# Mixer gates and up-projections in token-major chunks, with mixed values transposed afterwards and part of y's norm scaled on GpSimd

**Trace summary.** The page is one execution under the profiler, slowest core; times in us unless marked ns, Lnnn a source line. Parts: engine busy times, 40 slices in busy tenths (PEclk is TensorE's granted clock), DMA queues, the critical chain, the costliest instruction groups (busy, mean ns, idle before and its releaser), DMA issues.

```text
span 1486.5 us, 18111 instructions
## 1 busy us (share of the span) xinstructions
PE 1358.8 (91%) x6713; PEld 980.8 (66%) x6713; DVE 1064.0 (72%) x2115; ACT 678.8 (46%) x1246; POOL 298.0 (20%) x260
## 2 busy tenths in 40 slices
PE   9999999999999887787878687788999999999998
PEld 9999989789895333333333233333499888998876
DVE  6977688766698777776777677665787665766664
ACT  7765976674553222222122222222364575645663
POOL 0000000000035554444435444443200000000000
PEclk9999999999999999998989989999999999999999
DMA  8444555445979999999999999999765555454542
GB/s 303 154 174 142 185 177 167 152 157 184 344 287 393 421 421 421 420 423 421 421 421 421 421 422 421 422 420 422 310 231 174 166 184 185 162 177 143 167 144 86
DMA packets 78487, 418.78 MB, mean 282 GB/s; under 512 B 8816, under 2 KB 9008, under 8 KB 45376
## 3 DMA queue, kind: packets, MB, share of 16 engines
q0 software_dynamic: 36864, 268.45, 43.6%
q1 hardware_dynamic: 41536, 149.17, 30.5%
HBM read 416.51 MB, written 1.08 MB: 281 GB/s over the span
## 4 chain that ended last, share of the span: by engine, by line
PE 58%; DMA 27%; DVE 9%; ACT 3%; issue 2%; POOL 1%; DVEq 0%; SPq 0%; POOLq 0%; ACTq 0%
DMA AR<-in_peer_uv,C 15%; PE ps L1118 14%; PE ps L1120 14%; PE ps L1119 14%; DMA SLAB<-in_peer_uv,C 12%; PE ps L1434 8%; DVE AR L2371 1%; DVE wlo L2072 1%; DVE SLAB L2371 1%; POOL SLAB L2624 1%; ACT whi L1612 1%; PE ps L1367 1%; POOL AR L2624 0%; ACT AR L1831 0%; DVE AR L2213 0%
## 5 line engine op out<-in xcount | busy, mean ns | idle before, releaser
L2072 DVE TENSOR_TENSOR wlo<-raw,whi 128x1024 fp32r<-128x1024 f32 x246 | 298.9, 1222 | 148.7 <-ACT whi L1612 148.0
L1434 PE MATMUL ps<-SLAB,AR 128*128 128x512 f32 x520 | 258.9, 650 | 59.5 <-ACT AR L1831 59.5
L1612 ACT ACTIVATE whi<-raw 128x1024 fp32r<-128x1024 f32 x246 | 258.9, 1057 | 118.8 <-PE ps L1120 103.7
L1434 PE MATMUL ps<-AR 128*128 128x512 f32 x504 | 248.3, 643 | 55.8 <-ACT AR L1831 55.6
L1118 PE MATMUL ps<-XH,whi 128*128 128x256 f32 (+1 forms) x896 | 261.6, 292 | 0.6 <-DVE XL L2312 0.6
L2624 POOL DMA_INDIRECT AR<-in_peer_uv,C x126 | 140.8, 1118 | 588.5 <-DVE C L2027 416.7
L1120 PE MATMUL ps<-XH,wlo 128*128 128x256 f32 (+1 forms) x896 | 254.2, 284 | 0.0
L1119 PE MATMUL ps<-XL,whi 128*128 128x256 f32 (+1 forms) x896 | 254.1, 284 | 0.0
L1434 PEld LDWEIGHTS ps<-SLAB,AR 128*128 128x128 f32 x520 | 105.3, 207 | 207.8 <-issue 125.3
L1434 PEld LDWEIGHTS ps<-AR 128*128 128x128 f32 x504 | 101.2, 205 | 197.2 <-issue 118.2
L2371 DVE CUSTOM_DVE_ANT_0 SLAB<-SLAB,AR 128x1024 f32<-128x1024 f32 x130 | 158.3, 1223 | 72.7 <-DMA SLAB<-in_peer_uv,C 72.7
(11 more groups left out here) (407 smaller groups left out, 1720.7 us busy)
## 6 DMA issues: line engine op xcount, KB each, us to landing
raw<-in_stream SPq DMA_DIRECT2D x246, 512.0 KB, 3.8
AR<-in_stream SPq DMA_DIRECT2D x9, 512.0 KB, 8.1
AR<-scr SPq DMA_DIRECT2D x8, 512.0 KB, 4.8
SLAB<-in_peer_uv,C POOLq DMA_INDIRECT x130, 28.2
AR<-in_rows SPq DMA_DIRECT2D x4, 512.0 KB, 5.0
AR<-in_peer_uv,C POOLq DMA_INDIRECT x126, 28.2
AR<-in_con SPq DMA_DIRECT2D x1, 1280.0 KB, 6.7
AR<-in_xin SPq DMA_DIRECT2D x2, 512.0 KB, 9.5
```

What stands on the lines that cost most here:

```text
L1434: t = pe.matmul(ps[2 * i + half][:, :], d, rows_in[:, 512 * half:512 * half + 512], start=c == 0, stop=c == 127)
L1612: a.activation(in_two(whi[i % NS][:, :]), src, ACT.Copy).then_inc(*hi.up(i))
L2072: v.tensor_tensor(in_two(wlo[i % NS][:, :]), src, in_two(whi[i % NS][:, :]).bitcast(F32), ALU.subtract).then_inc(*lo.up(i))
```

**Old kernel.**

| what | value |
|---|---|
| median of three runs | 1486.52 us |
| the profiled execution | 1488.33 us, span 1486.5 us |
| PE, busy share | 91% |
| DVE, ACT, POOL, busy share | 72%, 46%, 20% |
| mean DMA rate | 282 GB/s |
| chain that ended last | PE 58%, DMA 27%, DVE 9%, ACT 3%, issue 2% |
| matmuls of 256 or 272 columns, L1118 | 896, mean 292 ns |
| matmuls of 512 columns, L1118 | 416, mean 410 ns |

**Task.**

```python
proj = hn @ w_in                      # q,k,v,g | z | x,B,C | gate_a, gate_b (1024 columns each)
ya = o @ w_up_gla                     # 1024 rows -> 1024
yb = rmsnorm(y * silu(z)) @ w_up_ssd  # 2048 rows -> 1024; four norm groups of 512
mixed = sigmoid(gate_a) * ya + sigmoid(gate_b) * yb
h = x + mixed @ w_out
```

**Modification.** The 16 gate chunks, the 8 chunks of ya and the 16 chunks of yb become kind N; gates and x chunks still alternate, each gate block of 512 features holding two of the four stream banks over its four chunks, while x chunks rotate over the other two. GA and GB now lie tokens by features. The gate, ya and yb evictions go over 512 columns of one token tile instead of 256 tokens of one feature block. The mixed value is transposed by TensorE in eight pairs of 128x128, and split from PSUM. The scale of y's norm in groups 0 to 2 is applied by GpSimd in place and followed by a plain transpose; group 3 keeps the multiplication by a diagonal matrix. The wait for y's transposed blocks in yb is set to two blocks ahead.

```diff
-    at = [8240, 5136]
-    out = []
+    out, x_at, gates = [], 5136, 0
     for which in GATES_XS:
-        out.append(("T", "w_in", at[which], 1, 1024))
-        at[which] += 128
+        if which:
+            out.append(("T", "w_in", x_at, 1, 1024))
+            x_at += 128
+        else:
+            out.append(("N", "w_in", 8240 + 512 * (gates // 4), 1, 1024, gates % 4))
+            gates += 1
...
-        ("T", "w_up_gla", 0, 8, 1024),
+        ("N", "w_up_gla", 0, 2, 1024),
         ("N", "w_in", 3088, 4, 1024),
-        ("T", "w_up_ssd", 0, 8, 2048),
+        ("N", "w_up_ssd", 0, 2, 2048),
...
+    def gates_chunk(n):
+        blk, kk = divmod(n, 4)
+        pair = (0, 1) if blk % 2 == 0 else (2, 3)
+        yield from next_chunk("N")
+        i = at["next"] - 1
+        for tt in range(2):
+            yield from one_tile("gates", i, pair[tt], tt, kk, 8)
+            if kk == 3:
+                yield say("gate", blk, tt, i, pair[tt])
+            if tt == 0:
+                yield from side_step(2)
+                yield from side_step(3)
+        done.add(("used", i))
+        at["banks"] = ((2, 3) if blk % 2 == 0 else (0, 1))
+        yield from silu()
+        yield from side_step()
+
+    n_gates = n_xs = 0
+    for which in GATES_XS:
+        if which:
+            yield from stream_T("gx", [n_xs], x_evicted)
+            n_xs += 1
+        else:
+            yield from gates_chunk(n_gates)
+            n_gates += 1
+    at["banks"] = (0, 1, 2, 3)
     yield from silu()
     yield from until(("oT", 1, 1))
-    yield from stream_T("ya", range(8), plain("ya"))
+    yield from stream_N("ya", 2, 8, plain("ya"))
...
     def mix_side():
-        for f in range(4):
-            while ("yb", f) not in done:
-                yield PAUSE
-            yield from mix_all()
-            yield PAUSE
-
-    def yb(f, i, b):
-        yield say("yb_add", f, i, b)
-        done.add(("yb", f))
-        mixed.append(f)
+        while ("yb", 0, 1) not in done:
+            yield PAUSE
+        for _ in range(2):
+            yield PAUSE
+        for k in range(4):
+            yield say("mix", k)
+            yield PAUSE
+
+    def mix_last():
+        yield PAUSE
+        yield PAUSE
+        for k in range(4, 8):
+            yield say("mix", k)
+        at["steps"] = 1
+        yield PAUSE
+        yield say("gain_in")
+
+    def yb(blk, tt, i, b):
+        yield say("yb_add", blk, tt, i, b)
+        done.add(("yb", blk, tt))
 
     def y_ready(f):
-        yield from until(("yT", f if f < 8 else min(15, f + 4)))
+        yield from until(("yT", min(15, f + 2)))
+
+    def mix_ready(k):
+        yield from until(("mix", k))
 
     side(mix_side())
     at["steps"] = 2
-    yield from stream_T("yb", range(8), yb, kt=16, ready=y_ready)
+    yield from stream_N("yb", 2, 16, yb, ready=y_ready)
     yield from side_all()
-    yield from mix_all()
     pending += EXTRA
-    at["steps"] = 1
-    yield say("gain_in")
+    side(mix_last())
...
-    yield from stream_N("out", 2, 8, out)
+    yield from stream_N("out", 2, 8, out, ready=mix_ready)
...
-        GA = place("GA", 7120, 2048).rearrange("p (f t) -> p f t", f=8)
-        GB = place("GB", 9168, 2048).rearrange("p (f t) -> p f t", f=8)
+        GA = place("GA", 7120, 2048).rearrange("p (i c) -> p i c", i=2)
+        GB = place("GB", 9168, 2048).rearrange("p (i c) -> p i c", i=2)
...
-                    on.wait_ge(*dve.of(("y_root", max(g, 1))))
+                    on.wait_ge(*(dve.of("last_diagonals") if g == 3 else pool.of(("y_scaled", g))))
                     bank(b)
-                    pe.matmul(ps[b][:, 0:128], Y[:, 0, c], DY[:, g % 2, 0, :], start=True, stop=True)
-                    pe.matmul(ps[b][:, 128:256], Y[:, 1, c], DY[:, g % 2, 1, :], start=True, stop=True).then_inc(*side.up(("yT", f)))
+                    if g < 3:
+                        pe.transpose(ps[b][:, 0:128], Y[:, 0, c], ident)
+                        m = pe.transpose(ps[b][:, 128:256], Y[:, 1, c], ident)
+                    else:
+                        pe.matmul(ps[b][:, 0:128], Y[:, 0, c], DY[:, 0, :], start=True, stop=True)
+                        m = pe.matmul(ps[b][:, 128:256], Y[:, 1, c], DY[:, 1, :], start=True, stop=True)
+                    m.then_inc(*side.up(("yT", f)))
...
+                elif step == "mix":
+                    k, = at
+                    b, f = 4 + k % 4, slice(128 * k, 128 * k + 128)
+                    on.wait_ge(*dve.of(("yb", k // 4, 1)))
+                    bank(b)
+                    pe.transpose(ps[b][:, 0:128], GA[:, 0, f], ident)
+                    pe.transpose(ps[b][:, 128:256], GA[:, 1, f], ident).then_inc(*side.up(("mix", k)))
+                    free[b] = dve.of(("mix", k))
...
-                    a.activation((GA if f < 8 else GB)[:, f % 8, :], ps[b][:, 0:TX], ACT.Tanh, scale=0.5).then_inc(*act.up(("gate", f)))
+                    c = 512 * (blk % 2)
+                    a.activation((GA if blk < 2 else GB)[:, tt, c:c + 512], ps[b][:, :], ACT.Tanh, scale=0.5).then_inc(
+                        *act.up(("gate", blk, tt)))
...
+                    a.activation(MXH[:, TX * k:TX * k + TX], ps[4 + k % 4][:, 0:TX], ACT.Copy, scale=0.5).then_inc(*act.up(("mix", k)))
...
-                    v.scalar_tensor_tensor(GA[:, f, :], GA[:, f, :], 1.0, ps[b][:, 0:TX], ALU.add, ALU.mult).then_inc(*dve.up(("ya", f)))
+                    blk, tt, i, b = at
+                    ga = GA[:, tt, 512 * blk:512 * blk + 512]
+                    on.wait_ge(*prod.of((i, tt)))
+                    on.wait_ge(*act.of(("gate", blk, tt)))
+                    v.scalar_tensor_tensor(ga, ga, 1.0, ps[b][:, :], ALU.add, ALU.mult).then_inc(*dve.up(("ya", blk, tt)))
...
-                    if g >= 2:
-                        on.wait_ge(*side.of(("yT", 4 * (g - 2) + 3)))
-                    for n in groups:
-                        diagonals(("y_root", n), DY[:, n % 2, :, :], SM[:, 16 + 2 * n:18 + 2 * n])
+                    if g == 3:
+                        diagonals("last_diagonals", DY, SM[:, 22:24])
...
-                    v.scalar_tensor_tensor(GB[:, f, :], GB[:, f, :], 1.0, ps[b][:, 0:TX], ALU.add, ALU.mult).then_inc(*dve.up(("yb_gate", f)))
-                    on.wait_ge(*dve.now())
-                    v.tensor_tensor(GA[:, f, :], GA[:, f, :], GB[:, f, :], ALU.add).then_inc(*dve.up(("yb", f)))
+                    blk, tt, i, b = at
+                    ga, gb = (g[:, tt, 512 * blk:512 * blk + 512] for g in (GA, GB))
+                    on.wait_ge(*prod.of((i, tt)))
+                    on.wait_ge(*act.of(("gate", 2 + blk, tt)))
+                    v.scalar_tensor_tensor(gb, gb, 1.0, ps[b][:, :], ALU.add, ALU.mult).then_inc(*dve.up(("yb_gate", blk, tt)))
+                    on.wait_ge(*dve.now())
+                    v.tensor_tensor(ga, ga, gb, ALU.add).then_inc(*dve.up(("yb", blk, tt)))
...
-                    v.scalar_tensor_tensor(MXL[:, t], GA[:, f, :], 0.5, MXH[:, t].bitcast(F32), ALU.mult, ALU.subtract).then_inc(
+                    v.scalar_tensor_tensor(MXL[:, t], ps[4 + f % 4][:, 0:TX], 0.5, MXH[:, t].bitcast(F32), ALU.mult, ALU.subtract).then_inc(
...
+                if step == "y_root":
+                    g, = at
+                    if g == 3:
+                        continue
+                    on.wait_ge(*dve.of(("root", ("y", g))))
+                    for n in ((0, 1), (), (2,))[g]:
+                        for i in range(2):
+                            yg = Y[:, i, 512 * n:512 * n + 512]
+                            k = 16 + 2 * n + i
+                            gp.tensor_scalar(yg, yg, SM[:, k:k + 1], None, ALU.mult).then_inc(*pool.up(("y_scaled", n)))
```

More of the change, by code:

```diff
@@ L84, in chunk_plan @@
     chunks = []
-    for kind, name, c0, n, k in tile_order():
+    for kind, name, c0, n, k, *parts in tile_order():
         width, rows = (128, 1024) if kind == "T" else (512, 256)
         group = 4 if kind == "T" and k > 1024 else 1
-        chunks += [(kind, name, c0 + width * (g + i), kk, k) for g in range(0, n, group) for kk in range(k // rows)
+        chunks += [(kind, name, c0 + width * (g + i), kk, k) for g in range(0, n, group) for kk in (parts or range(k // rows))
                    for i in range(group)]
@@ L438, in order_of_work, with x_evicted @@
     side(first_side())
[L440 to L445, removed]
+    def x_evicted(f, i, b):
         if f >= 8:
@@ L451, in gate_or_x @@
             side(ssd_side(f // 4))
-    gates, xs = [("gate", f) for f in range(16)], [("x", f) for f in range(16)]
-    yield from stream_T("gx", [(xs if which else gates).pop(0) for which in GATES_XS], gate_or_x)
+    def gates_chunk(n):
[23 more added lines that the diff above has]
+    at["banks"] = (0, 1, 2, 3)
     yield from silu()
     yield from until(("oT", 1, 1))
-    yield from stream_T("ya", range(8), plain("ya"))
+    yield from stream_N("ya", 2, 8, plain("ya"))
     def y_side(g):
@@ L491, in order_of_work @@
     yield say("h_in")
```

(100 more changed lines are left out.)

**After the run.** Change in run time: +0.98%.

The changed kernel took 1501.91 us (median of four runs, 1499.2 to 1503.56) against 1486.47 us before: ratio 1.0098, 95% interval 1.0087 to 1.011. It is 15.4 us slower. The profiled execution took 1503.56 us, with a span of 1501.8 us against 1486.5 us.

The account below looks back on a forecast made before the run. TensorE was taken as the bound: 1.9 and about 1 us saved against 1.8 us of transposes and 0.8 us of switches, about level; 1 to 2 us of waits gave 1487.5 us, 8 in 10 between 1482.5 and 1492.5 us.

Parts of the forecast that it names:

- TensorE sets the pace, so its own work is the sum.: Where the change acts, TensorE is busy nearly throughout; count its own work, level within about 1 us, then waits.
- The last six x chunks rotate over two banks instead of four: End of the gates and x stage, VectorE busy: each of these chunks may hold TensorE up some tenths of a microsecond.
- 1 to 2 us on all three together: Waits from the last six x chunks, mixed blocks 4 to 7, and y's first transposes behind GpSimd: 1 to 2 us.
- Wider matmuls: 1.9 us less in yb and about 1 us less in the gates and ya: 512-column instead of 256-column matmuls: 1.9 us less over yb's 16 chunks, about 1 us over the other 24.
- Eight switches to the transposes and back, 0.8 us.: TensorE's matmul pipeline going over to the mixed value's transposes and back: eight times an estimated 0.1 us, 0.8 us added.
- Scale on GpSimd: a possible wait of y's transposes.: y's first transposes now wait for GpSimd, where TensorE already idles 0.6 us; part of 1 to 2 us of waits.
- Blocks 4 to 7 of the mixed value in time for the output projection.: They must be joined, transposed and split within the output projection's first two chunks; part of 1 to 2 us of waits.
- What is lost here reaches the end in full.: The gathers that follow are bound by DMA and start later by whatever is lost, so the end shifts equally.
- The strongest way to the other side: No waits open, 512-column matmuls gain 4.8 us in 40 chunks, transposes cost 1.8 us: 3 us or more faster, 1483 us.

**Why the prediction was wrong.**

The forecast was 1487.5 us, 1482.5 to 1492.5 us, most likely no change; the kernel took 1501.91 us. The main cause is the reuse of PSUM banks at the start of three of the four gate blocks. Gates and x chunks hold two banks each and swap them at every new block, so a gate block starts in a bank whose result the convolution on ScalarE and VectorE has not read yet: TensorE waits 12.9 us there, and then runs part of the chunk at half clock. With the bank pairs kept fixed and nothing else altered the kernel took 1485.69 us, 16.2 us less than with the swap; with three gate chunks of the kernel before put into the bank of the chunk ahead of them, and nothing else altered, it took 1508.67 us instead of 1486.72 us.

- **TensorE sets the pace, so its own work is the sum.** Right, and the rest of the change shows it: from ya to the end of the output projection the kernel with fixed pairs takes 158.2 us against 161.0 us before.
- **The waits: "The last six x chunks rotate over two banks instead of four", and "1 to 2 us on all three together".** This is the step that failed. I looked for the shortage of banks at the end of the stage, where it costs 0.34 us, and not at the start of the gate blocks, where it costs 12.9 us and which stood in the sum with nothing. For a bank that is shared out in pairs the question is not how many banks a stream rotates over but how many chunks lie between the last use and the next. Before, it was three others; after a swap it is none (one for the first bank of the first block, which cost 1.7 us), and an eviction of 2.1 us of instructions then costs 3.7 to 5.5 us, because it stands in the queues of ScalarE and VectorE behind weight chunks and side work. The order of work and the bank numbers in the diff were enough to see this.
- **The clock.** It was not in the sum. After waits of 3.7 and 5.5 us the 512-column matmuls start 0.43 us apart for a while instead of 0.23 us. Against the kernel with fixed pairs the stage of gates and x is 15.7 us longer, of which 11.8 us are waits (13.2 against 1.4 us); the other 3.9 us go to this.
- **Wider matmuls: 1.9 us less in yb and about 1 us less in the gates and ya.** In yb 256 columns were 0.12 us apart and 512 are 0.227 us, so the 16 chunks gain 2.5 us. The whole of ya to out fell by 2.8 us with fixed pairs, though 1.8 us of transposes were added. The stage of gates and x gained nothing: it took 123.6 us against 123.0 us.
- **Eight switches to the transposes and back, 0.8 us.** No run shows this term. Around eight transposes in the output projection all distances together are eight times 0.11 us and two times 0.23 us, so a switch costs nothing there.
- **Scale on GpSimd: a possible wait of y's transposes.** No wait of TensorE ends with GpSimd in the trace, though its six scalings take 1.7 us each. What I left out is on the other side: a transpose costs TensorE 0.11 us and a multiplication by a diagonal 0.22 us, so 12 blocks save 2.6 us, of which a longer wait amid y's transposes (1.5 against 0.6 us) takes 0.9 us. With y's scale back on TensorE and VectorE, besides the fixed pairs, the stretch from ya to the output projection took 159.5 against 158.2 us, but the kernel 1485.97 against 1485.69 us, so no gain of the whole is shown. The Trainium skill, "Perfetto Trace Analysis", Transposes, advises the transpose form over a standard matmul; the trace agrees for these 128x128 blocks of f32.
- **Blocks 4 to 7 of the mixed value in time for the output projection.** Right: the output projection starts and goes on behind these transposes without a wait, and the 16 transposes start 0.11 us apart as counted.
- **What is lost here reaches the end in full.** Right: behind the output projection the kernel before took 1086.1 us and the changed one 1087.7 us.
- **The strongest way to the other side** was faster, to 1483 us. With the collisions out of the way the kernel came to 1485.69 us against 1486.72 us before, so even then about a third of that way.

The numbers add up. Against fixed pairs there are 11.8 us of waits and 3.9 us of clock in the gates and x. Another 1.5 us lie in the stretch from ya to out (159.7 against 158.2 us): both kernels have the same 1.5 us wait of a y transpose, but in the changed one the granted clock is 0.93 from 320 to 340 us, and 1.00 with fixed pairs. That the clock makes these 1.5 us is read from the two traces and was not tried by itself. That makes 17.2 us of the 17.4 us between the spans of the two profiled executions; the medians lie 16.2 us apart.

**What to carry to other kernels.**

When the accumulators of a stream move from one bank per chunk to a pair held over several chunks, write down bank by bank who used it last before each start, and how many chunks ago: a slow eviction costs most of itself with no chunk between (4.3 us from the last matmul to the release, 3.7 us of wait). One chunk between was not always enough: it cost at most 0.34 us among the last x chunks, but 1.7 us at the first gate block, where the release came 6.8 us after the last matmul. With two or more between, no wait for a convolution is left. The Trainium skill, "Perfetto Trace Analysis", Matmuls, says that independent groups should rotate through different banks so that the evacuation of one overlaps the matmuls of the next; this kernel did rotate before, and the changed one lost 16.2 us where the first block and two swaps broke the rotation. And price such a wait above its length, as TensorE may come back from it at half clock.

**What was not expected of the hardware.**

- TensorE came back at the lower clock from waits of 3.7 to 5.7 us in a stage where it was otherwise busy: 5 us windows show 0.50 to 0.67 of the clock behind them, and the matmuls start 0.43 us apart for 512 columns and 0.21 us for 256. Two waits of 1.7 and 1.9 us at the first gate block, with six matmuls between them, did not bring the clock down. A single one of 5.3 us at the same place did, in the kernel before with three gate chunks put into the bank of the chunk ahead of them.
- The same 1.5 us wait amid y's transposes was followed by full clock in the kernel with fixed pairs and, in the changed one, by 0.74 of it in the 5 us window that holds its greater part and 0.92 in the next 5 us; what decides between the two was not tried.
- A real 128x128 f32 product costs TensorE twice a transpose of the same size, 0.22 against 0.11 us.
